# Three gathered rows instead of four per batch of the spread, and lent slots returned at row 40 instead of 56

### Which function is being tuned?

```python
def chunk(xc):                       # 128 tokens
    ...                              # picks e (128 of 16384 experts a token) and gates g
    ue = u[e]
    ve = v[e]
    act = jax.nn.gelu(jnp.einsum('ted,td->te', ue, xc).astype(jnp.float32), approximate=False)
    h = (g * act).astype(x.dtype)
    return jnp.einsum('te,ted->td', h, ve)
```

### What does the change do?

VectorE adds three rows of the first block behind the one-hot rows of each of the 16 batches (48 in all) where it added four (64), and the loop behind the spread adds the other 80 (64 before), four an iteration. The eight wide slots are used up to row 40 (56 before), and from there the four of `vring` alone.

```diff
-    VWIDE, NWIDE = 2 * VRING, 56
+    VWIDE, NWIDE, BUBBLE = 2 * VRING, 40, 3
...
                 for b in range(TB):
                     weighted_hots(l, b)
-                    add_rows(l, 0, b * VRING, VRING)
-                with v.Fori(0, (PICKS - TB * VRING) // VRING) as it:
-                    add_rows(l, 0, TB * VRING, VRING, it, VRING)
+                    add_rows(l, 0, b * BUBBLE, BUBBLE)
+                with v.Fori(0, (PICKS - TB * BUBBLE) // VRING) as it:
+                    add_rows(l, 0, TB * BUBBLE, VRING, it, VRING)
                 add_half(l, 0, 0)
```

### What does the profiler show before the change?

How to read it: one execution, slowest core, us unless ns; L and a number is a source line. 1 busy time by engine, 2 the same in 40 slices (tenths; PEclk the granted TensorE clock), 3 DMA queues, 4 the chain that set the end, 5 groups by cost and what they waited for, 6 DMA issues and landing times.

```text
span 3594.7 us, 38882 instructions
## 1 busy us (share of the span) xinstructions
PE 2057.3 (57%) x11260; PEld 1846.3 (51%) x11260; DVE 2703.1 (75%) x3790; ACT 939.1 (26%) x2025; POOL 2078.0 (58%) x1446
## 2 busy tenths in 40 slices
PE   7888620013102699997899898510023003799995
PEld 7767520013102588886888777510013003688884
DVE  3754999999999855556466656999999999755556
ACT  3544200049403400000455433100069205300000
POOL 4336877767787444343644356877767786434343
PEclk9999765555555699998899999855555556799997
DMA  6344889999999899998545455889999998899996
GB/s 208 112 135 138 319 313 376 374 366 375 377 403 338 304 373 368 362 384 324 181 148 152 130 169 167 295 356 375 374 364 373 376 396 318 318 371 371 368 383 249
DMA packets 260466, 1094.82 MB, mean 305 GB/s; under 512 B 25728, under 2 KB 26368, under 8 KB 193280
## 3 DMA queue, kind: packets, MB, share of 16 engines
q0 software_dynamic: 147456, 805.37, 57.7%
q1 hardware_dynamic: 110880, 283.15, 23.3%
q10 hardware_dynamic: 2016, 4.93, 0.4%
HBM read 1090.73 MB, written 2.10 MB: 304 GB/s over the span
## 4 chain that ended last, share of the span: by engine, by line
DVE 44%; DMA 21%; PE 15%; issue 9%; POOL 7%; ACT 2%; DVEq 0%; POOLq 0%; SPq 0%; ACTq 0%
DVE ring L1277 23%; DMA vring<-in_peer_v_dram,idxs 18%; DVE ps L1324 6%; PE ps L829 5%; PE ps L830 5%; PE ps L831 5%; POOL ring L468 4%; DMA ring<-in_peer_u_dram,idxs 2%; DVE onehot L1310 2%; ACT prob L634 1%; DVE topi L1219 1%; DVE pos L1219 1%; DVE top L1216 1%; ACT w_hi L563 1%; POOL w_lo L445 1%
## 5 line engine op out<-in xcount | busy, mean ns | idle before, releaser
L1277 DVE CUSTOM_DVE_ANT_0 ring<-ring,xt 128x2048 f32<-128x2048 f32 x512 | 1186.5, 2373 | 45.8 <-DMA ring<-in_peer_u_dram,idxs 29.6
L468 POOL DMA_INDIRECT ring<-in_peer_u_dram,idxs x512 | 964.8, 1884 | 360.6 <-DVE act L1277 180.2
L1324 DVE SCALAR_TENSOR_TENSOR ps<-vring,act,ps 128x1024 f32<-128x1024 f32 x456 | 587.7, 1289 | 414.8 <-DMA vring<-in_peer_v_dram,idxs 406.4
L998 PE MATMUL ps<-spread,vblk 128*128 (+1 forms) x4096 | 887.1, 380 | 1.3 <-ACT spread L710 1.3
L998 PEld LDWEIGHTS ps<-spread,vblk 128*128 128x128 f32 x4096 | 779.9, 190 | 108.4 <-ACT spread L710 1.9
L492 POOL DMA_INDIRECT vring<-in_peer_v_dram,idxs x456 | 435.4, 955 | 612.6 <-DVE ps L1324 521.0
L445 POOL TENSOR_TENSOR w_lo<-raw,w_hi 128x512 fp32r<-128x512 f32 (+1 forms) x264 | 486.4, 1850 | 435.3 <-ACT w_hi L563 415.3
L971 PE MATMUL ps<-ident,pickf 128*128 128x128 f32 x8 | 2.8, 447 | 868.6 <-DVE act L1298 868.6
L983 PE MATMUL ps<-onehot 128*128 128x128 f32 x1024 | 237.2, 425 | 397.6 <-ACT spread L710 267.7
L829 PE MATMUL ps<-xT_hi,w_hi 128*128 128x256 f32 x1312 | 393.4, 300 | 112.3 <-POOL w_lo L445 96.1
L971 PEld LDWEIGHTS ps<-ident,pickf 128*128 128x128 f32 x8 | 1.2, 204 | 869.5 <-DVE act L1298 869.5
(11 more groups left out here) (157 smaller groups left out, 2503.6 us busy)
## 6 DMA issues: line engine op xcount, KB each, us to landing
vblk<-in_peer_v_dram SPq DMA_DIRECT2D x256, 512.0 KB, 6.7
raw<-in_b_w_qkv_dram SPq DMA_DIRECT2D x96, 512.0 KB, 3.8
raw<-in_peer_w_q_dram SPq DMA_DIRECT2D x64, 512.0 KB, 4.6
raw<-in_a_w_qkv_dram SPq DMA_DIRECT2D x40, 512.0 KB, 3.8
raw<-in_a_w_o_dram SPq DMA_DIRECT2D x32, 512.0 KB, 3.9
raw<-in_b_w_o_dram SPq DMA_DIRECT2D x32, 512.0 KB, 4.6
ring<-in_peer_u_dram,idxs POOLq DMA_INDIRECT x512, 9.2
vring<-in_peer_v_dram,idxs POOLq DMA_INDIRECT x456, 6.9
```

What stands on the lines that cost most here:

```text
L468: pool.indirect_dma_start(out=ring[:, r, :], out_offset=None, in_=peer_u.rearrange("l e d -> (l e) d"), in_offset=bass.IndirectOffsetOnAxi ...
L998: last = pe.matmul(ps[:, c // 2, (c % 2) * T * P:(c % 2 + 1) * T * P], vblk[:, r, c * P:(c + 1) * P], spread[:, :, at_, :], start=first an ...
L1277: v.tensor_tensor_reduce(ring[:, r, :], ring[:, r, :], xt[:, t, :], 1.0, 0.0, ALU.mult, ALU.add, act8[:, r:r + 1]).then_inc(slot_free, 1)
L1324: v.scalar_tensor_tensor(out=acc, in0=vslot(j), scalar=act[:, t, bass.ds(it * stride + col + r, 1)], in1=acc, op0=ALU.mult, op1=ALU.add).t ...
```

### What were the times without the change?

| | |
|---|---|
| time, median of 3 (lowest to highest) | 3603.18 us (3601.34 to 3604.1) |
| profiled execution, its time / its span | 3596.89 / 3594.7 us |
| busy: VectorE / GpSimd / TensorE / ScalarE | 2703.1 / 2078.0 / 2057.3 / 939.1 us |
| HBM read, mean rate | 1090.73 MB, 304 GB/s |

### What was expected?

The prediction took VectorE to pace the spread and the gathered rows' chain to set the stage's end. Per layer 29.5 - 20.8 = 8.7 us slower, 17.4 us over both against 3603.2, gave 3620 us, range 3605 to 3630.

### What happened to the run time?

The kernel now needs 0.57% more time.

The changed kernel took 3624.51 us (median of 4, 3621.59 to 3625.72) against 3602.32 us (median of 4, 3601.34 to 3604.1): 22.2 us or 0.6% slower, ratio 1.0057 with a 95% interval of 1.0045 to 1.007. The profiled execution took 3621.59 us (span 3619.5), that of the kernel before 3596.89 us (span 3594.7), so the two traces differ by 24.8 us.

A forecast was written before the change was run, and what follows sets the result against it.

The forecast's parts named there:

- The spread gets shorter by 16 x 1.30 = 20.8 us.: Second block's spread: 16 adds per layer leave it at 1.30 us each, so the walk starts and ends 20.8 us earlier.
- the earlier return of the lent slots: End of the spread: slots go back about as long before its end as they did, so it was given nothing.
- The walk keeps its length and hides as many rows.: TensorE's walk over 128 expert blocks: length unchanged, rows added at 41 to 42 per 100 us, as many hidden.
- The 16 rows are left over behind the walk, at 1.84 us each, 29.5 us.: Behind the walk: the 16 rows not added in the spread cost 1.84 us each as four slots turn over, 29.5 us.
- the sum of 8.7 us a layer: Whole stage, per layer: 29.5 us lost behind the walk less 20.8 us gained in the spread, 8.7 us slower.
- strongest way to a faster kernel: Behind the walk: rows turn over at little more than VectorE's 1.30 us, about 3595 us; chance of faster 0.08.

### Why was the prediction right in sign and size, and where two of its terms were off?

**The main cause.** The kernel became 22.2 us slower mainly because 16 added rows per layer left the spread (the stretch in which VectorE makes one-hot rows and adds gathered rows between them), where a row costs VectorE 1.29 us and VectorE sets the pace, for the stretch behind TensorE's walk over the expert blocks, where a row costs about 1.9 us. Measured over both layers, the stretch behind the walk grew from 32.1 to 83.0 us and from 18 to 45 rows: 50.9 us for 27 rows, 1.89 us each. The spread gave back 16.4 us a layer. With the walk's +0.5 us that is 9.6 us a layer, 19.2 over both. Three rows a batch with the lent slots returned only at row 48 kept most of the loss in the timed runs (ratio 1.0051, 1.003 to 1.0073, against 1.0057, 1.0045 to 1.007, for the change), and the return at row 40 with four rows a batch made 1.0013 (0.9998 to 1.0029). How exactly the loss splits is open: in single traces three rows alone cost 4.8 us a layer and both steps together 9.6.

**"The spread gets shorter by 16 x 1.30 = 20.8 us."** Mis-sized: it got shorter by 16.4 us. The step that failed is the sentence that gave the earlier return of the lent slots (the four that the walk's block loads need) nothing, because they go back about as long before the spread's end as they did. From row 40 on the rows come through four slots while the walk's first loads run, and the first row that needs one of the four again (row 44, counted from 0) stands ahead of the last batch's one-hot rows: its add waited 3.87 us for its gather (3.48 us in layer two). Before, the row in that place (row 60) stood behind the last one-hot rows, and its wait of 1.65 us held up no batch. With three rows a batch and the return at row 48 that wait was gone and TensorE's products of the spread ended 20.8 us sooner than before, as the sum had it; the walk's first loads then came 8.62 us late instead, and the walk started only 12.9 us sooner. So neither return gives the walk the full 20.8 us. The timed difference between these two kernels of three rows is within their intervals.

**"The walk keeps its length and hides as many rows."** Right: 442.3 to 444.8 us in all four walks, with 185 to 188 rows added in them, at a DMA rate of 370 to 371 GB/s.

**"The 16 rows are left over behind the walk, at 1.84 us each, 29.5 us."** The price was right (1.89 us measured), the number a little high: 13.5 rows more per layer stood behind the walk, 25.5 us. In the kernel before, the last two rows of the spread's 64 were added only once the walk had begun, so 14 rows and not 16 left the stretch ahead of it; the rest is half a row more in the walk (187 after, 186.5 before on the mean). The two misses, 4.4 us too much gain and 4.0 us too much loss, nearly cancel, and that is luck: it is why the sum of 8.7 us a layer came close to 9.6. The forecast of 3620 us lay 4.5 us below the 3624.5 measured.

**What sets the 1.9 us.** The round trip of four slots. One turn in the kernel before is 1.30 us for the add, 0.8 us to the next gather's issue, 5.1 us to its landing and 0.2 us to the add of its row, 7.4 us for four rows; where the next gather stands behind another one on GpSimd, its issue comes 2.3 us after the add, and with 5.75 us to landing the turn is 9.5 us. The prediction's strongest way to a faster kernel, rows behind the walk at little more than VectorE's 1.30 us, doesn't happen with four slots. With eight slots for the last rows it does: 13 rows in 18.52 us, 1.42 each, and the changed kernel with this added took 3614.4 us, still slower than the kernel before in the same series (3604.84 us; ratio 1.003, 1.0013 to 1.0046).

The Trainium skill, "DMA: Bandwidth & Descriptors", section "Anatomy of one DMA — SWDGE (gpsimd) path", fits one GpSimd-issued DMA as 2.0 us plus its bytes over 436 GB/s; as an estimate from that page a row of 512 KB would take 3.2 us. The trace disagrees for rows with up to three others in flight: 5.1 to 5.8 us at the end of the chain, and that is the figure to plan slots by.

**Why the direction was to be had from the profile.** The end of the stage hangs on two branches: TensorE's walk, which starts when the spread is complete, and the rows, which go on behind it. Before, the rows ended last by 13 to 19 us in every layer, so a change that only starts the walk sooner, and gives that time's rows to the later stretch, loses. The opposite step shows the second branch: with five rows a batch the last row came 7.0 us sooner, but the walk ended 18.4 us later and became the last to end, and the kernel took 1.0013 (1.0002 to 1.0025) times as long as the kernel before. Four rows stands near the place where the branches balance.

**What stays open.** Besides the share of the early return, the part outside the two stages: 3 of the 22.2 us by the medians, 5.6 of the 24.8 between the two traces. There the spread of layer one began 3.9 us later, in code the change doesn't touch; in the four other kernels it began at about 1127 to 1130 us too, against 1122.9 in the kernel before, whose profiled execution was 5.4 us faster than its median. That fits an early run better than an effect of the change, but no run settles it.

### What carries over to other kernels?

Work used to fill the gaps of one stage isn't free to move: price a unit where it is done and where it would go, by what ends last there, here 1.3 us on a busy engine against 1.9 us through four buffers. When two branches meet at the end of a stage, note which ends last and by how much; that margin bounds the gain, and starting the other branch sooner gains nothing. Where a stream is bound by the round trip of its buffers, more buffers for its last rows (such as those the finished branch gives up) can bring the price of a row down, here from about 1.9 to 1.42 us; on the kernel before, with its four rows a batch, this was not tried.

### What did the runs show of the hardware?

- With only the gathers running, four in flight moved 234 to 265 GB/s (behind the walk, in the kernel before and the changed one); with the block loads of a second queue beside them the two moved 370 to 371 GB/s together. The Trainium skill, "DMA: Bandwidth & Descriptors", section "Queues, rings and completion order", says that each DMA engine goes round-robin between the queue rows that have work. The trace shows the sharing, though not the order of turns: the median gather lands in 5.3 us behind the walk, with only other gathers in flight, and in 7.0 to 7.5 us beside the loads.
- GpSimd sent one gathered row (512 KB) every 1.24 us when no slot was missing (1688.53, 1689.77, 1691.01 and 1692.26 us in the kernel with eight slots at the end, where the loop is written out), so its issue sits just below VectorE's 1.29 us for an add. With four slots the tail ran at 1.8 to 1.9 us a row, above both, though a gather that stands behind another on GpSimd lengthens a turn.
